# A transformer block on one core: the order of the late adaLN conditioning parts around the second norm, and filler matmuls at the norm

**Profile.** The page is one execution under the profiler, slowest core; times in us unless marked ns, Lnnn a source line. Parts: engine busy times, 40 slices in busy tenths (PEclk is TensorE's granted clock), DMA queues, the critical chain, the costliest instruction groups (busy, mean ns, idle before and its releaser), DMA issues.

```text
span 1505.9 us, 21868 instructions
## 1 busy us (share of the span) xinstructions
PE 1476.7 (98%) x7296; PEld 1234.8 (82%) x7296; DVE 1329.0 (88%) x2227; ACT 764.7 (51%) x1188; POOL 1028.0 (68%) x740
## 2 busy tenths in 40 slices
PE   7999999999999999999999999999999999999997
PEld 5887778888887888888888888888888888888886
DVE  5497666687999999979979999999999999999997
ACT  4644432433545555554554545555555555555553
POOL 6643224333787777778867777777777777777776
PEclk8999999899999999999999999999999999999999
DMA  9335447222676898989979999999999999999995
GB/s 363 103 106 175 155 154 252 84 84 85 195 238 212 267 306 260 311 263 305 316 266 390 381 397 397 391 403 399 397 396 396 394 398 395 393 402 400 391 398 193
DMA packets 219582, 444.58 MB, mean 295 GB/s; under 512 B 22360, under 2 KB 128984, under 8 KB 219232
## 3 DMA queue, kind: packets, MB, share of 16 engines
q1 hardware_dynamic: 174432, 309.04, 57.9%
q0 software_dynamic: 45056, 134.38, 23.4%
HBM read 407.68 MB, written 35.67 MB: 294 GB/s over the span
## 4 chain that ended last, share of the span: by engine, by line
PE 82%; DVE 7%; POOL 4%; DMA 3%; issue 2%; DVEq 2%; ACT 1%; POOLq 0%; SPq 0%; ACTq 0%
PE ps L1842 13%; PE ps L1815 7%; PE ps L1851 7%; PE ps L1818 7%; PE ps L1821 7%; PE ps L1767 6%; PE ps L1768 6%; PE ps L1769 6%; PE ps L1516 4%; PE ps L1518 4%; PE ps L1517 4%; PE ps L1781 2%; POOL coef L690 2%; DMA ada<-w_ada 2%; POOL rows L684 1%
## 5 line engine op out<-in xcount | busy, mean ns | idle before, releaser
L641 POOL TENSOR_TENSOR wlo<-raw,whi 128x1024 fp32r<-128x1024 f32 x178 | 428.6, 2422 | 292.5 <-ACT whi L723 291.6
L690 POOL DMA_INDIRECT coef<-gelu_spill,coef_at x256 | 320.2, 1251 | 82.8 <-issue 78.0
L684 POOL DMA_INDIRECT rows<-w_stream,row_at x256 | 245.8, 960 | 77.9 <-issue 77.6
L723 ACT ACTIVATE whi<-raw 128x1024 fp32r<-128x1024 f32 x176 | 186.2, 1060 | 144.3 <-PE ps L1769 101.9
L1842 PE MATMUL ps<-acts,whi 128*128 128x512 f32 x1024 | 253.1, 389 | 0.0
L1842 PEld LDWEIGHTS ps<-acts,whi 128*128 128x128 f32 x1024 | 192.1, 188 | 40.5
L1767 PE MATMUL ps<-whi,acts 128*128 128x512 f32 x512 | 200.1, 391 | 1.9 <-ACT gout L895 1.9
L1768 PE MATMUL ps<-wlo,acts 128*128 128x512 f32 x512 | 199.6, 390 | 0.0
L1769 PE MATMUL ps<-whi,acts 128*128 128x512 f32 x512 | 199.2, 389 | 0.0
L1455 DVE SCALAR_TENSOR_TENSOR ps<-rows,coef,ps 128x1024 f32<-128x1024 f32 x126 | 162.4, 1289 | 11.2 <-issue 0.9
L953 ACT ACTIVATE phi<-prod 128x256 fp32r<-128x256 f32 x128 | 53.5, 418 | 226.5 <-DVE prod L1426 226.5
(11 more groups left out here) (252 smaller groups left out, 2587.7 us busy)
## 6 DMA issues: line engine op xcount, KB each, us to landing
raw<-w_stream SPq DMA_DIRECT2D x304, 512.0 KB, 5.6
values_in<-w_stream SPq DMA_DIRECT2D x128, 512.0 KB, 7.7
ada<-w_ada SPq DMA_DIRECT2D x32, 512.0 KB, 4.5
gelu_spill<-gout SPq DMA_DIRECT2D x64, 256.0 KB, 5.2
gate_spill<-gblock SPq DMA_DIRECT2D x8, 2048.0 KB, 10.6
gates<-gate_spill SPq DMA_DIRECT2D x32, 512.0 KB, 8.5
ada<-w_ada SPq DMA_DIRECT2D x32, 256.0 KB, 7.2
rows<-w_stream,row_at POOLq DMA_INDIRECT x256, 6.6
```

The source lines that it names most:

```text
L641: g.tensor_tensor(wlo[:, s, :], raw[:, s, :], whi[:, s, :].bitcast(F32), ALU.subtract)\
L684: g.indirect_dma_start(rows[m % ROWS][:, :], None, w_front.rearrange("c p n -> (c p) n"), bass.IndirectOffsetOnAxis(row_at[:, t * P + n:t ...
L690: g.indirect_dma_start(coef[:, t, n:n + 1], None, gelu_dram.rearrange("t p g (e o) -> (t p g e) o", o=1), bass.IndirectOffsetOnAxis(coef_a ...
```

**Starting point.**

| what | value |
|---|---|
| median of 3 runs | 1506.41 us (1503.56 to 1509.64) |
| profiled execution, its own time | 1507.71 us |
| its span in the profile | 1505.9 us |
| mean granted TensorE clock | 0.991 |
| TensorE matmul busy | 1476.7 us (98% of the span) |
| VectorE busy | 1329.0 us (88%) |
| ScalarE busy | 764.7 us (51%) |
| GpSimd busy | 1028.0 us (68%) |
| chain that ended last, TensorE's share | 82% |

**Reference program.**

```python
mod = jax.nn.silu(c) @ w_ada[l] + b_ada[l]
sh1, sc1, g1, sh2, sc2, g2 = jnp.split(mod, 6, axis=-1)
h = modulate(rms_norm(x, norm1_g[l]), sh1, sc1)
p = h @ w_in[l]
...
y = jnp.concatenate([y_conv, y_att], axis=-1) @ w_out[l]
x = x + g1[:, None, :] * y
h2 = modulate(rms_norm(x, norm2_g[l]), sh2, sc2)
y2 = peer_ffn(h2, w_peer_q[l], sub_keys_1[l], sub_keys_2[l], expert_u[l], expert_v[l])
x = x + g2[:, None, :] * y2
```

**Patch.** The late parts are taken in the order 2, 4, 3, 5 instead of 2, 4, 5, 3. The second norm's shift (part 3) is summed by TensorE behind the sixth chunk of the out projection. Of the last gate (part 5) 5 tiles are taken during the out projection; the last 3 are taken by VectorE behind the normed tiles, and TensorE sums them behind the first two query chunks. TensorE gets 3, 4 and 5 filler matmuls of 512 columns around the norm's steps; nothing reads their results.

```diff
--- before.py
+++ after.py
@@ -52,9 +52,10 @@
 ADA = 48
 
 
-LATE_PARTS = (2, 4, 5, 3)
+LATE_PARTS = (2, 4, 3, 5)
 HEAD_TILES = (0, 3, 3, 2, 3, 2, 3, 2, 1)
-OUT_TILES = (2, 2, 2, 2, 2, 2, 1, 0)
+OUT_TILES = (2, 2, 2, 2, 2, 0, 0, 0)
+LAST_TILES = 3
 ADA_RING = 2
 ADA_LATE = len(LATE_PARTS) * DK
 
@@ -416,6 +417,9 @@
         def head_tiles(h):
             return range(sum(HEAD_TILES[:h]), sum(HEAD_TILES[:h + 1]))
 
+        def last_tiles():
+            return range(ADA_LATE - LAST_TILES, ADA_LATE)
+
         def out_tiles(j):
             first = sum(HEAD_TILES) + sum(OUT_TILES[:j])
             return range(first, first + OUT_TILES[j])
@@ -538,6 +542,8 @@
                 for a in out_tiles(j):
                     ada_load(a)
                 load_front(C_OUT + RING + j)
+            for a in last_tiles():
+                ada_load(a)
             for c in range(C_OUT + RING + DK, C_U):
                 load_front(c)
             for e in range(7):
@@ -1256,10 +1262,12 @@
                 v.scalar_tensor_tensor(xt[:, j, :], ps[:, j % 2, :], sh(2, j), xt[:, j, :], ALU.mult, ALU.add)\
                  .then_inc(x_updated, 1)
                 ada_late(out_tiles(j))
-            take_mod(3, 3)
+                if j == DK - 2:
+                    take_mod(2, 3)
             token_reciprocals()
             modulated(3)
-            take_mod(2, 4, bank=6)
+            ada_late(last_tiles())
+            take_mod(3, 4, bank=6)
 
             def rank_scores(c):
 
@@ -1712,6 +1720,9 @@
                 if j >= 2:
                     pe.wait_ge(x_updated, j - 1)
                 project(C_OUT + j, ps[:, j % 2, :], yhi, ylo)
+                if j == DK - 3:
+                    pe.wait_ge(mod_ready, QUARTERS + 2)
+                    late_modulation(2)
 
             def token_sums(tile, first=False, final=False):
 
@@ -1720,17 +1731,22 @@
                               skip_group_check=True)
                 return last
 
-            pe.wait_ge(mod_ready, QUARTERS + 2)
-            late_modulation(3, total=adasum3)
+            def filler(n):
+                for _ in range(n):
+                    mm(ps[:, 0, :], yhi[:, 0, column(0)], yhi[:, 0, :], start=True, stop=True)
+
             pe.wait_ge(sq_added, DK - 1)
             token_sums(sqsum, first=True)
+            pe.wait_ge(x_updated, DK - 1)
+            filler(3)
             pe.wait_ge(sq_ready, 2 * DK)
             token_sums(sq2[:, (DK - 1) % 2, :], final=True).then_inc(ss_ready, 1)
+            filler(4)
             for t in range(TT):
                 pe.wait_ge(diag_ready, t + 1)
                 last = mm(rstds[1][:, column(t)], ones[:, :], diag[:, t, :], start=True, stop=True)
             last.then_inc(rstd_ready, 1)
-            late_modulation(2, bank=6)
+            filler(5)
 
 
             def key_scores(c):
@@ -1745,6 +1761,7 @@
             pe.wait_ge(keys_in, 16)
             project_as_ready([C_PEER, C_PEER + 1], [ps[:, 0, :], ps[:, 1, :]], ahi, alo,
                              [(k, (ahi_ready, DK + k + 1), lo_parts(1, k)) for k in range(DK)])
+            late_modulation(3, total=adasum3, bank=6)
             key_scores(0)
             for c in range(2, 2 * PH):
                 pe.wait_ge(pq_taken, c - 1)
```

**Outcome.** Change in run time: +0.46%.

| | median | range |
|---|---|---|
| before | 1507.81 us | 1503.56 to 1513.52, 8 runs |
| changed | 1513.86 us | 1511.6 to 1517.98, 8 runs |

The ratio is 1.0046, with a 95% interval of 1.0029 to 1.0062: the changed kernel is 6.9 us slower (4.4 to 9.3, as that ratio of 1507.81 us; the two medians themselves are 6.05 us apart). The profiled execution has a span of 1513.6 us and took 1515.41 us.

What follows compares the result with a forecast made beforehand. TensorE's chain to the key scores was taken as the bound: they start near 291 us instead of 288.56, half clock adds 2 us, together some 4 us lost, so the end moves to 1510.5 us, range 1504 to 1516 us.

Steps and rivals of the forecast that it cites:

- The gain at the norm: At the second norm, VectorE's first normed product comes about 2.9 us earlier, near 269.5 us instead of 272.44.
- The modulation moved into the out projection: A modulation of 1.92 us leaves the chain at the norm and costs the same inside the out projection.
- The load behind the normed activations: Behind the norm, a conditioning tile's load waits until VectorE has taken the first tile, then takes 4.4 us.
- The sum: Behind the norm: 281.4, plus 1.3 first tile, 4.4 load, 1.3 own term, give 288.4 us; TensorE waits until then.
- the half clock: After 5.6 us of TensorE idling: modulation 1.9 to 3.2 us, then half clock for about 4 us of work, another 2 us.
- the end of the first two query chunks: Behind the norm, TensorE is done with these chunks near 282.8 us, the normed activations ending near 281.4 us.
- Behind it no further loss: Behind the loss at the norm TensorE is busy throughout, so the kernel's end moves as much, some 4 us.
- The other side: Last tile arrives without holding TensorE and 5.5 us won at the norm stay, for 1501 us; chance of faster 0.05.

**Why the forecast of no change beyond 0.5% and a small loss was right, and where it was off.**

The forecast was 1510.5 us (1504 to 1516), some 4 us above the 1506.41 us then known and within 0.5% of it. Measured were 1513.86 against 1507.81 us, a ratio of 1.0046 (1.0029 to 1.0062). In microseconds that is a loss of 6.9 (4.4 to 9.3), and 1.4 us of the distance from 1510.5 to 1513.86 is the median of the kernel before, which came out higher. Direction and mechanism held; the loss was larger than forecast.

**The main cause.** The change moved three conditioning tiles of the last gate from the out projection to behind the normed activations. Their ring has two buffers, so the load of the last tile waits until VectorE has taken the third last. TensorE idled 4.67 us for that, and then ran at half clock. The traces are compared by the second key scores behind the norm, counted from the first matmul of the out projection: they started at 75.85 us before and at 81.68 us as changed, 5.83 us later. With only these three tiles put back into the out projection, and all the rest of the change kept, they started 9.12 us earlier than as changed, and the ratio to the kernel before fell from 1.0046 to 0.9986 (0.997 to 1.0002). Of the 9.12 us the idle time of 4.67 us and 4.22 us of half clock make up 8.89; the second is what the stretch from the modulation to these key scores lost when the wait was filled with 20 matmuls and the modulation started at the same time (12.46 us without them, 8.24 with them).

**The gain at the norm.** The step said that the first normed product would come 2.9 us earlier; it came 2.74 us earlier from the start of the out projection (53.26 to 50.52 us), and VectorE's pace behind it was unchanged (normed tiles complete 2.73 us earlier). The modulation moved into the out projection was forecast to cost there what it cost before: 1.92 us before, 1.84 us there. Most of this gain does not come from the fillers. With all of them left out the product still came at 50.52 us, and with the last tile in a third buffer and no fillers at 51.12 us. It comes from the wait and the modulation that no longer stand ahead of the token sums: the sums ran at full clock with fillers (0.95 and 1.05 us) and without them (0.95 and 1.02), against 1.81 and 1.84 us before, and the spreading of the diagonals took 1.16 us instead of 2.08.

**The load behind the normed activations.** The sum was 1.3 us for a tile, 4.4 for the load, 1.3 for the last tile. The trace shows 1.30, 4.02 and 1.29 us (the forecast calls the load that of the third last tile; it is the last tile's that waits, until the third last is taken). From the sum the modulation was to start 69.22 us from the start of the out projection, and that is where it started. This exact match is luck: the normed tiles were complete 0.15 us later than forecast and the hand-overs between the terms took 0.24 us that the sum left out, which the load, 0.38 us shorter than forecast, made good. The Trainium skill, "DMA: Bandwidth & Descriptors", section "Anatomy of one DMA — SWDGE (gpsimd) path", gives about 2.0 us of fixed cost and the bytes at 436 GB/s, for transfers that GpSimd issues; for the tile's 512 KB that would be an estimate of 3.2 us. This load is issued by SyncE, with weight chunks asked for from 0.4 us behind it on, and took 4.02 us: no cheaper than that estimate. The same page, "Rules for kernel authors", advises to issue a load early and to wait late; here the ring of two made the load late however early its instruction stood.

**The step that was mis-sized: the half clock.** The forecast saw it coming, but put it at up to 1.3 us in the modulation (1.9 to 3.2 us) and 2 us behind. Measured it was 4.22 us in all: the modulation took 3.58 us instead of 1.95, longer than the upper end of the forecast, the first key scores 2.05 instead of 1.14, and the query chunk behind them began at half clock too. With a middle value for the modulation the forecast counted under 3 us. This shortfall of some 1.6 us is most of the difference between the 4 us forecast and the 5.83 us that the second key scores lost in the trace. The other step that was off is the end of the first two query chunks: forecast with the normed tiles as the limit, 1.4 us behind them, it came 2.2 us behind them (64.56 us from the start of the out projection, against 62.37). That only shortened the idle time, 4.67 us instead of the 5.6 us forecast.

**Behind it no further loss.** The forecast said that TensorE is busy throughout and the end moves as much. From the second key scores to the last transposes the kernel took 1201.9 us before and 1200.4 us after. The same stretch varied from 1200.4 to 1206.8 us over the eight profiles, so the step is borne out to within a few microseconds and no closer.

**The other side.** It said that the last tile would not hold TensorE and 5.5 us would be won. With the tiles in the out projection the last tile indeed does not hold it, and the kernel is 0.14% faster (interval 0.3% faster to 0.02% slower, so not told from no change), and 3.29 us faster in the trace. The 5.5 us were reckoned too high by the forecast's own terms: from the 5.8 us between 282.8 and 288.56 the modulation of 1.9 us, which still stands behind the query chunks, had to be taken off.

**What stays open.** The profile without fillers has its second key scores 2.5 us earlier than the changed kernel, because the clock fell later behind the wait; its timed ratio, 1.0042 (1.0028 to 1.0056), doesn't show it. Why the clock falls at that moment in one profile and earlier in another was not settled. The timed runs can't say either whether the change costs more than the 5.83 us of the trace, as their interval is 4.4 to 9.3 us.

**What to carry to other kernels.**

Work moved "behind" a stage brings its loads along: with a ring of n buffers, item n+1 can't be asked for before the first is taken, so three items left over in a ring of two put a whole load (4.02 us here) on the path. A load that waits like this also holds back those behind it in the order of its queue: here SyncE issued nothing for 29.2 us (257.08 to 286.31 in the profile), which in this case did not reach TensorE. Price a new wait of TensorE twice, once as idle time and once as the matmuls at half clock behind it; here the second (4.22 us) was nearly as dear as the first (4.67 us), and filler matmuls in the wait recovered it in the trace. Put fillers where a wait is certain: those around the norm, where the path ran through VectorE, changed nothing measurable.

**What the runs showed of the hardware that was not expected.**

A short gap was enough. With the last tile in a third buffer TensorE idled only 2.00 us and then ran one-column matmuls, and the granted clock went from 1.00 to 0.91 and 0.50, that is from 2.4 to 1.2 GHz, and stood at 0.50 for between 6 and 7 us of key scores and dense matmuls; it cost 3.21 us. With nine matmuls of 512 columns in that gap it stayed at 1.00. With a third buffer and no fillers at the norm the gap was 1.51 us, and the clock fell all the same, from 1.00 to 0.54, once the modulation and the first key scores were done. The Trainium skill, "TensorE: Matmul & The Clock Gate", section "What's actually happening", states that the array's clock is one of two levels, set by how busy it has been lately; in all eight profiles the undisturbed stretches here show 1.00 or 0.50, and values between stand where a stretch holds a change of level. The same page, "Wait — 56ns, not 53.3ns?", has start to start times of 426.7 and 215.7 ns for 512 columns at the two levels; here they are 0.43 us, which agrees, and 0.23 us, some 5% longer.

The moment of the fall differed between executions in like situations: behind an idle time of 4.67 us the modulation was already at half clock (3.58 us), behind one of 3.56 us it was not (1.99 us), and the key scores after it were (2.06 us); behind one of 1.51 us both ran at full clock (1.95 and 1.14 us), and only the query chunk after them did not. Before the out projection, where all kernels of this study do the same work, the profiles differ by up to 3.8 us, and behind the second key scores by up to 6.4 us, so single profiles of kernels that differ by less have to be compared from a common event.
